# An encoder layer on 8 cores: late bias rows, residual rows and rotary tables in the load order, and the own tokens' mean square taken from x's means

### What is the reference?

```python
h = x                                    # (512, 2048) float32
u = rmsnorm(h, attn_norm_g)
qa, ka, va, qb, kb, vb = split(u @ w_in) # 8 query and 2 key heads of 128 in each of the groups A and B
oa = global_axial_attention(rope(rmsnorm(qa)), rope(rmsnorm(ka)), va)
ob = window_sink_attention(qb, kb, vb, rel_bias_table[t5_bucket(rel)], sink)   # |i-j| <= 128, masked outside
h = h + concat(oa, ob) @ w_out
h = h + square(relu(rmsnorm(h) @ w_up)) @ w_down                               # 8192 hidden
h = h + sigmoid(rmsnorm(h) @ w_gate) * rmsnorm(p @ ple_w)
out = rmsnorm(h)
# rmsnorm(x, g) = x * rsqrt(mean(x*x) + 1e-6) * g
```

### Which lines change?

The bias rows, sinks and mask are asked for behind unit 23 (in place of behind units 9 and 16), the residual rows h behind unit 30 (13) and p with two gains behind unit 31 (18), cos behind unit 16 and sin behind 17 (both 11), the q and k gains behind unit 18 (12). The parts that the bias rows are made from go behind x block 1. x block 0 and unit 0 come in two halves each in place of four quarters. The own tokens' mean square is no longer ScalarE's square of h with a sum over partitions: two one-column products copy the own rows of x_ms, ahead of the last two query units.

```diff
--- before.py
+++ after.py
@@ -224,7 +224,7 @@
         bank = ctx.enter_context(nc.psum_tensor("bank", [P, 8, COLS], f32))
 
         slot_in = [sem(f"slot_in{s}") for s in range(SLOTS)]
-        first_x_in, first_w_in = ([sem(f"first_{a}_in{b}") for b in range(CB)] for a in "xw")
+        first_x_in, first_w_in = ([sem(f"first_{a}_in{b}") for b in range(2)] for a in "xw")
         last_in = [sem(f"last_in{b}") for b in range(CB)]
         consts_in = {n: sem(f"{n}_in") for n in ("ident", "attn_g", "rope", "qk_g", "sinks", "bias_parts", "valid", "p", "later_g",
                                                  "h", "final_g", "ple_g")}
@@ -314,13 +314,12 @@
 
             sp.dma_start(ident[:, :], c_ident).then_inc(consts_in["ident"], 16)
             sp.dma_start(norm_g[:, 0, :], attn_norm_g).then_inc(consts_in["attn_g"], 16)
-            for k in range(CB):
-                part = slice(k * P, (k + 1) * P)
-                sp.dma_start(raw[:, 0, :].rearrange("p (t c) -> p t c", t=TT)[:, :, part], x_v[:, :, part]).then_inc(first_x_in[k], 16)
-                sp.dma_start(raw_of(0)[:, cols(k)], weights[0, :, cols(k)]).then_inc(first_w_in[k], 16)
-                if k == 1:
-                    load_bias_parts()
+            for n in range(2):
+                part, half = slice(n * 2 * P, (n + 1) * 2 * P), slice(n * FOLD, (n + 1) * FOLD)
+                sp.dma_start(raw[:, 0, :].rearrange("p (t c) -> p t c", t=TT)[:, :, part], x_v[:, :, part]).then_inc(first_x_in[n], 16)
+                sp.dma_start(raw_of(0)[:, half], weights[0, :, half]).then_inc(first_w_in[n], 16)
             load_x(1)
+            load_bias_parts()
             late = min(u for u in range(U_OUT, UNITS) if BEFORE[u] and BEFORE[u][1] >= ATTENTION_DONE)
             for u in range(1, UNITS - 1):
                 load(u)
@@ -328,20 +327,20 @@
                     load_x(u // 5 + 1)
                 if u == 7:
                     store_bias()
-                if u == 9:
-                    load_bias()
-                if u == 11:
+                if u == 16:
                     sp.dma_start(cos[:, :, :], c_cos.rearrange("(t p) c -> p t c", p=P)).then_inc(consts_in["rope"], 16)
+                if u == 17:
                     sp.dma_start(sin[:, :, :], c_sin.rearrange("(t p) c -> p t c", p=P)).then_inc(consts_in["rope"], 16)
-                if u == 12:
+                if u == 18:
                     sp.dma_start(qk_gain[:, 0, :], q_norm_g.to_broadcast([P, HD])).then_inc(consts_in["qk_g"], 16)
                     sp.dma_start(qk_gain[:, 1, :], k_norm_g.to_broadcast([P, HD])).then_inc(consts_in["qk_g"], 16)
-                if u == 13:
-                    load_folded(h, x[OWN0:OWN0 + TOK, :], "h")
-                if u == 16:
+                if u == U_OUT - 1:
+                    load_bias()
                     sp.dma_start(sinks[:, :], sink_logits.to_broadcast([P, HEADS])).then_inc(consts_in["sinks"], 16)
                     sp.dma_start(valid[:, :], c_valid.to_broadcast([P, BAND])).then_inc(consts_in["valid"], 16)
-                if u == 18:
+                if u == U_OUT + 6:
+                    load_folded(h, x[OWN0:OWN0 + TOK, :], "h")
+                if u == U_OUT + 7:
                     sp.dma_start(p_tok[:, :], p).then_inc(consts_in["p"], 16)
                     sp.dma_start(norm_g[:, 1, :], mlp_norm_g).then_inc(consts_in["later_g"], 16)
                     sp.dma_start(norm_g[:, 2, :], gate_norm_g).then_inc(consts_in["later_g"], 16)
@@ -423,7 +422,7 @@
 
             def transpose_x(k):
                 if k < CB:
-                    pe.wait_ge(first_x_in[k], 16)
+                    pe.wait_ge(first_x_in[k // 2], 16)
                 elif k % CB == 0:
                     pe.wait_ge(slot_in[k // CB], 16)
                 if k >= 2:
@@ -474,12 +473,18 @@
                     transpose_x(k + 2)
                 if k == KT - 1:
                     pe.wait_ge(xt_done, KT)
-                    norm_sum(N_X, 1)
                 if k % GROUPS == GROUPS - 1:
                     for n in range(k - GROUPS + 1, k + 1):
                         if n == k:
                             pe.wait_ge(xt_done, k + 1)
                         unit(q_unit(n), B_Q, xt[:, n, OWN0:OWN0 + TOK], n == 0, n == KT - 1)
+                        if n == KT - 3:
+
+                            pe.wait_ge(x_mean, 1)
+                            for s in range(2):
+                                last = pe.matmul(bank[rows(s), B_NORM, 0:1], ident[:, 0:TOK], x_ms[:, OWN0 // P:OWN0 // P + 1],
+                                                 start=True, stop=True)
+                            last.then_inc(norm_mm, 1)
 
             def transpose_ka():
                 pe.wait_ge(norm_mean, N_X + 1)
...
@@ -652,7 +657,7 @@
                 act.activation(x_hi[:, s % X_RING, 0:w], xt[:, k, 0:w], ACT.Copy).then_inc(x_hi_done, 1)
                 u = kv_unit(s)
                 if u == 0:
-                    act.wait_ge(first_w_in[s], 16)
+                    act.wait_ge(first_w_in[s // 2], 16)
                 elif s % GROUPS == 0:
                     act.wait_ge(slot_in[SLOT[u]], FILL[u])
                 act.activation(w_hi[:, s % W_RING, :], raw_of(u)[:, cols(s % GROUPS)], ACT.Copy).then_inc(w_hi_done, 1)
@@ -662,9 +667,6 @@
             act.wait_ge(consts_in["attn_g"], 16)
             for k in range(KT):
                 halves_of(k)
-                if k == KT - 3:
-                    act.wait_ge(consts_in["h"], 32)
-                    act.activation(junk[:, :], h[:, :], ACT.Square, accum_out=sumsq[:, N_X, 0:1]).then_inc(h_squared, 1)
                 if k % CB == CB - 1:
                     b = k // CB
                     for t in range(TT):
@@ -857,7 +859,8 @@
                 dve.wait_ge(norm_mm, which + 1)
                 dve.tensor_scalar(ms[:, which:which + 1], bank[:, B_NORM, 0:1], 1.0 / D, EPS, ALU.mult, ALU.add).then_inc(norm_mean, 1)
 
-            folded_mean(N_X)
+            dve.wait_ge(norm_mm, N_X + 1)
+            dve.tensor_copy(ms[:, N_X:N_X + 1], bank[:, B_NORM, 0:1]).then_inc(norm_mean, 1)
 
             dve.wait_ge(x_normed, 1)
             dve.wait_ge(kv_step, KT)
```

More of the change, by code:

```diff
@@ L610, in _ @@
                         pe.wait_ge(p_ready, 1)
-                        norm_sum(N_MLP, 2)
+                        norm_sum(N_MLP, 1)
                 if c == 0:
@@ L626, in _ @@
                     if c == 0 and k == FB:
-                        norm_sum(N_PLE, 3)
+                        norm_sum(N_PLE, 2)
             transpose_h(2)
@@ L634, in _ @@
                 if k == FB // 2:
-                    norm_sum(N_GATE, 4)
+                    norm_sum(N_GATE, 3)
             for b in (0, 2, 1, 3):
@@ L640, in _ @@
                     last.then_inc(gate_mm, 1)
-            norm_sum(N_FINAL, 6)
+            norm_sum(N_FINAL, 5)
         @block.scalar
```

### What did one profiled run look like?

One profiled execution on the slowest core, in us unless ns is written; L12 is line 12 of the kernel. 1 busy time (PEld: TensorE's weight loads), 2 busy tenths in 40 slices (PEclk: granted clock), 3 DMA queues, 4 the chain that ended last, 5 costly groups with the idle time before them and its releaser, 6 DMA issues.

```text
span 641.3 us, 4911 instructions; the slowest of 8 cores (629.7 to 641.3 us)
## 1 busy us (share of the span) xinstructions
PE 487.0 (76%) x2018; PEld 197.2 (31%) x2018; DVE 96.4 (15%) x176; ACT 86.9 (14%) x208; POOL 17.4 (3%) x23
## 2 busy tenths in 40 slices
PE   8999979799999999866667666666666667666763
PEld 4464555588343333211112111112111112112111
DVE  4242256663401000000000000000000000001002
ACT  3241335472310002000000000001000001001002
POOL 0000222100000000000000000000000000000001
PEclk9998898889888889899999999999999999999897
DMA  7999999974899999999999999999999999999981
GB/s 171 344 331 288 268 358 343 340 272 190 250 331 323 342 339 349 346 348 332 338 346 345 344 346 326 345 342 347 346 336 333 344 347 349 346 323 343 343 300 39
DMA packets 35126, 203.55 MB, mean 317 GB/s; under 512 B 4144, under 2 KB 8304, under 8 KB 11552
## 3 DMA queue, kind: packets, MB, share of 16 engines
q1 hardware_dynamic: 34944, 202.98, 93.8%
q10 hardware_dynamic: 160, 0.26, 0.1%
HBM read 202.68 MB, written 0.54 MB: 317 GB/s over the span
## 4 chain that ended last, share of the span: by engine, by line
DMA 58%; PE 21%; DVE 1%; ACT 1%; issue 0%; POOL 0%; SPq 0%; POOLq 0%; DVEq 0%; ACTq 0%
DMA raw<-in_weights 37%; PE bank L421 13%; DMA raw_late<-in_weights 11%; DMA raw_last<-in_weights 10%; PE bank L443 1%; PE bank L446 1%; PE bank L449 1%; PE bank L542 1%; PE bank L523 1%; PE bank L531 1%; PE bank L500 0%; SPq L289 0%; PE bank L533 0%; ACT junk L692 0%; POOL q_rstd L406 0%
## 5 line engine op out<-in xcount | busy, mean ns | idle before, releaser
L421 PE MATMUL bank<-raw,act_b 128*64 128x512 f32 x416 | 105.0, 632 | 36.6 <-DMA raw<-in_weights 35.7
L421 PE MATMUL bank<-raw,act_a 128*64 128x512 f32 x368 | 91.0, 623 | 36.9 <-DMA raw<-in_weights 36.6
L421 PE MATMUL bank<-raw_late,act_a 128*64 128x512 f32 x200 | 50.6, 630 | 24.7 <-DMA raw_late<-in_weights 24.4
L421 PEld LDWEIGHTS bank<-raw,act_b 128*64 128x64 f32 x416 | 28.0, 141 | 104.5 <-issue 62.2
L421 PE MATMUL bank<-raw_late,act_b 128*64 128x512 f32 x176 | 43.1, 615 | 16.8 <-DMA raw_late<-in_weights 16.8
L421 PEld LDWEIGHTS bank<-raw,act_a 128*64 128x64 f32 x368 | 24.2, 140 | 102.0 <-DMA raw<-in_weights 63.6
L1020 DVE TENSOR_SCALAR y<-bank,rstd 128x512 f32<-128x512 f32 x4 | 3.0, 750 | 289.3 <-PE bank L421 289.3
L792 ACT ACTIVATE y<-bank,rstd 128x512 f32<-128x512 f32 x4 | 2.8, 688 | 313.8 <-PE bank L421 313.8
L443 PE MATMUL bank<-w_hi,x_hi 128*128 128x512 f32 x112 | 35.8, 438 | 5.5 <-ACT w_hi L658 5.5
L421 PE MATMUL bank<-raw,xt 128*64 128x512 f32 x128 | 34.4, 688 | 3.8 <-DMA raw<-in_weights 3.8
L446 PE MATMUL bank<-w_lo,x_hi 128*128 128x512 f32 x112 | 32.7, 410 | 0.8 <-DVE w_lo L834 0.8
(11 more groups left out here) (137 smaller groups left out, 258.5 us busy)
## 6 DMA issues: line engine op xcount, KB each, us to landing
raw<-in_weights SPq DMA_DIRECT2D x122, 1024.0 KB, 32.8
raw_late<-in_weights SPq DMA_DIRECT2D x48, 1024.0 KB, 33.3
raw_last<-in_weights SPq DMA_DIRECT2D x14, 1024.0 KB, 33.2
raw<-in_x SPq DMA_DIRECT2D x3, 1024.0 KB, 15.2
raw<-in_weights SPq DMA_DIRECT2D x8, 256.0 KB, 14.9
raw<-in_x SPq DMA_DIRECT2D x4, 256.0 KB, 5.6
bias<-bias_scratch SPq DMA_DIRECT2D x2, 384.0 KB, 9.2
h<-in_x SPq DMA_DIRECT2D x2, 256.0 KB, 13.4
```

The source lines that it names most:

```text
L421: last = pe.matmul(bank[rows(b // 2), banks[b % 2], :], act, raw_of(u)[:, cols(b)], start=start, stop=stop)
```

### How fast was the old version?

| | |
|---|---|
| time, median of 3 runs | 641.79 us (640.47 to 643.65) |
| the profiled execution's own time | 643.08 us |
| its span, slowest core (core 2) | 641.3 us |
| the spans of the 8 cores | 629.7 to 641.3 us |
| TensorE busy | 487.0 us (76%) |
| VectorE, ScalarE, GpSimd busy | 96.4, 86.9, 17.4 us |
| DMA | 203.55 MB, mean 317 GB/s |
| chain that ended last | DMA 58%, PE 21% |

### What did the forecast say?

After 200 us the weight stream was taken to bound the kernel, DMA full at 340 GB/s. Of x_rstd's 12 us delay 10 reach the end: 641.8 + 10 = 652 us, range 643.5 to 657.

### What happened to the run time?

New time over old: 1.0275, so slower.

The kernel with the change takes 659.17 us (median of 4 runs, 657.36 to 662.94), the kernel before beside it 641.13 us: ratio 1.0275, 95% interval 1.0228 to 1.0321, 18.0 us slower. The profiled execution took 657.36 us, 14.3 us more than that of before; it was the shortest of the four, as that of before lay above its median.

A forecast was written before the change was run, and what follows sets the result against it.

The forecast's parts named there:

- The main cause: On GpSimd, x_rstd runs behind the bias-plus-mask add, whose loads now land late; group B's start hangs on it, 12 us later.
- When x_rstd would run: On GpSimd: bias and mask land near 107 us, the add takes 3.5, x_rstd runs near 110.5 to 111.
- The sum: Landing time of bias and mask: 6.8 MB more ahead of them at 335 GB/s, 20 us, less some 2 us.
- The 2 us taken off for x in halves: In the landing of bias and mask: some 2 us less for fuller packets of x and the earlier start.
- What the loads give back: TensorE's waits for weights early on: fewer bytes in front of units 10 to 19 give back perhaps 5 us.
- How much reaches the end: From x_rstd to the kernel's end: an estimated 10 us of the 12 us delay reach the end, giving 652 us.
- The 2 us that it took off: Between x_rstd and the kernel's end: of 12 us delay only 10 were estimated to reach the end.
- The way to the other side: Small transfers overtake weights, bias and mask land by 94 us, x_rstd is not held: 637 us; over 0.5% faster given 0.1.

### Why was the prediction right in its cause and too small in its size?

- **The main cause was forecast, and it holds.** The prediction said that GpSimd would do x_rstd only behind bias plus mask, whose loads the change puts behind unit 23, and that group B's products hang on x_rstd. With the bias rows, sinks and mask late and nothing else changed, the kernel before took 659.94 us against 641.64. With all of the change but x_rstd moved ahead of the sinks and the add it took 638.37 us, where the changed kernel took 659.17. With only these three loads put back early the changed kernel took 642.71 us. So the wait of x_rstd for the late loads is the whole loss, and the rest of the change costs nothing.
- **When x_rstd would run: nearly right.** Forecast was a landing near 107 us and x_rstd at 110.5 to 111, 12 us late. It ran at 111.8 on the mean of the cores (98.4 before), 13.3 us late, and at 110.8 on cores 4 to 7, whose granted clock was not lowered. The sum assumed 335 GB/s; with the late loads in the stream the cores moved 288 GB/s on their mean from 88.8 to 110 us, and 342 with these loads early. The 2 us taken off for x in halves had no row behind them, and no run isolates them. That GpSimd takes its list in order is also what the Trainium skill has (Perfetto Trace Analysis, "Per-engine timelines": VectorE, ScalarE and GpSimd are strict FIFO); the trace agrees, with x_ms written at 86.8 us on core 5 and x_rstd, its reader, at 110.6.
- **What the loads give back: more than forecast, and lost.** Forecast was about 5 us of waits for weights. x_ms, which marks the end of group A's sums, came 7.3 us earlier on the mean of the cores (10.6 on core 5, at 86.8 us, not 97.4). All of it was lost, since TensorE then idled for x_rstd, 20.8 us on core 5; only with x_rstd ahead of the add could some of it be kept, 638.37 against 641.64 us.
- **How much reaches the end: here the prediction failed.** It let 10 us of the 12 reach the end and gave 652 us; the time grew by 18.0 us. The 2 us that it took off are there, but only up to group B's first product. Before, that product came 7.9 us after x_rstd, since TensorE still had query units to do, and after the change 6.1 us, so it was 11.5 us late where x_rstd was 13.3. At the end no such gain is left: the output projection started 12.2 us late (172.0 against 159.8) and the mean span over the cores grew by 13.7 us (649.5 against 635.8). From the q transposes to the output projection TensorE is busy without a break, before and after, and once the slots are free the same bytes remain at the same rate (340 and 341 GB/s from 200 to 600 us on the slowest cores). Cores 0 to 3, with their lower granted clock, have the larger part in this: on the other four, x_rstd was 11.9 us late, the output projection 10.0 and the end of the span 11.6.
- **From there to 18 us.** The forecast carried one core's delay over to the metric, which is the slowest core's time, and that grew by more. In the four executions behind the ratio the cores' mean span was 650.5 us, against 636.0 in 16 executions of the kernel before, 14.5 us more; their slowest core's span was 657.2 us on average, against 640.1, 17.1 us more. The slowest core thus lay 6.7 us above the mean core, and 4.1 before. Only one execution of each kernel was traced, so why the slowest core fell back further stays open. The two profiled executions differ by only 14.3 us, as the one of before lies 1.95 us above its median and the one of after 1.81 us below. The range up to 657 us had room for the 13.7 us, and not for this.
- **The way to the other side did not occur.** Small transfers did not overtake the weights: the sinks, 4 KB, took 24.6 us from issue to landing and the mask 23.9, as against 22.6 for a unit of 1 MB. The Trainium skill has (DMA: Bandwidth & Descriptors, "Queues, rings and completion order") that each DMA engine takes the descriptors of a ring in order; these numbers of the trace fit it.

What stays open: how much of a shift of x_rstd the end feels. With the late loads alone x_rstd ran 19.0 us late and the mean span grew by 16.2 us. With x_rstd 8.2 us early (90.2) group B's first product came 8.7 us early and the output projection 6.1, but the mean span fell by 3.1 us only. The mean rate from 200 to 600 us over the cores was 340.4 GB/s there and 341.5 before, an estimated 1.3 us of it; the rest was not traced.

### What carries over to other kernels?

A load that is put later moves every instruction behind its first reader in that engine's list, whether it needs the data or not: look up the reader's line, ask what stands behind it, and move the reader along with the load. Here the same late loads cost 18 us with the add ahead of x_rstd and gained 3 us with it behind. When a delay falls ahead of a stretch in which the bounding engine has no idle time, count nearly all of it (here x_rstd 13.3 us late put 13.7 us on the cores' mean span, and 19.0 us late put 16.2), allow for a slowest core that loses more than the mean one, and look for a second late gate (here the key gain) before forecasting a gain.

### What was not expected of the hardware?

The bias rows (a skewed read of 0.8 MB in pieces of 1.5 KB) with the mask (0.2 MB, also in such pieces) and the sinks fill the DMA engines without filling the bytes: from 88.8 to 110 us they were busy at a share of 1.02 and moved 256 GB/s on core 1, against 330 at a share of 0.99 when only these three loads were put back early. Which of the three weighs most was not separated.

The long wait also costs clock. On core 5 the granted clock was 0.82 from 92 to 100 us and 0.50, the 1.2 GHz level, from 100 to 116 us, in which TensorE did nothing, and 0.59 in the 8 us after. Three products of group B took 1.48 us at the start and 0.86 later. That an idle TensorE falls to 1.2 GHz is in the Trainium skill (TensorE: Matmul & The Clock Gate, "What's actually happening"), and the trace agrees.

```profile
116.69 1.62 PE L442 MATMUL bank<-w_hi,x_hi 128*128 128x512 f32 x3 [20.76 <-ACT w_hi L663]
118.11 1.48 PE L445 MATMUL bank<-w_lo,x_hi 128*128 128x512 f32 x3
...
125.19 0.86 PE L445 MATMUL bank<-w_lo,x_hi 128*128 128x512 f32 x3
```

The lines are TensorE's timeline of core 5 after: the first group B products, behind 20.76 us of idle time, and one line of products 7 us later. The lost clock does not show in the loss on this core: from group B's first product to the output projection this core took 53.2 us, before and after.
